# Sending the last eight weight chunks singly, and the last one in two halves

**Profiler page.** One profiled execution on the slowest core, in us unless ns is written; L12 is line 12 of the kernel. 1 busy time (PEld: TensorE's weight loads), 2 busy tenths in 40 slices (PEclk: granted clock), 3 DMA queues, 4 the chain that ended last, 5 costly groups with the idle time before them and its releaser, 6 DMA issues.

```text
span 498.8 us, 11309 instructions; the slowest of 8 cores (447.1 to 498.8 us)
## 1 busy us (share of the span) xinstructions
PE 477.7 (96%) x5227; PEld 181.0 (36%) x5227; DVE 373.6 (75%) x283; ACT 49.4 (10%) x123; POOL 16.7 (3%) x29
## 2 busy tenths in 40 slices
PE   3969999999999999999999999999999999999995
PEld 3533346656533333333333333334443333322221
DVE  1047903799979249839969939969699799999943
ACT  4012012400110131010001010000000100000002
POOL 3001112000100000000000000000000000000000
PEclk9989999999999999999999999999999999999999
DMA  7999999999999998999999999999999999999951
GB/s 275 409 433 423 346 346 428 423 428 411 410 431 426 427 361 335 423 432 426 427 430 423 426 428 426 424 425 423 424 428 426 425 426 430 428 423 426 430 242 63
DMA packets 16318, 199.46 MB, mean 400 GB/s; under 512 B 2043, under 2 KB 2253, under 8 KB 3328
## 3 DMA queue, kind: packets, MB, share of 16 engines
q1 hardware_dynamic: 15120, 195.57, 94.0%
q0 software_dynamic: 1008, 2.96, 1.6%
q10 hardware_dynamic: 144, 0.22, 0.1%
HBM read 197.50 MB, written 1.50 MB: 399 GB/s over the span
## 4 chain that ended last, share of the span: by engine, by line
PE 74%; DMA 11%; DVE 8%; issue 6%; SPq 1%; ACT 0%; DVEq 0%
PE ps L645 62%; DMA ring<-in_weights 11%; DVE part_b L937 7%; PE ps L665 3%; PE ps L609 3%; PE ps L568 2%; PE ps L669 1%; SPq L369 1%; PE ps L822 0%; PE ps L679 0%; PE ps L806 0%; PE ps L811 0%; PE ps L784 0%; PE ps L680 0%; DVE zg L917 0%
## 5 line engine op out<-in xcount | busy, mean ns | idle before, releaser
L645 PE MATMUL ps<-ring,xf 128*32 128x512 f32 (+1 forms) x1976 | 197.3, 557 | 0.0
L645 PEld LDWEIGHTS ps<-ring,xf 128*32 128x32 f32 x1976 | 63.4, 110 | 127.4 <-issue 127.4
L645 PE MATMUL ps<-ring,h_op 128*32 128x512 f32 x896 | 99.0, 593 | 3.5 <-DMA ring<-in_weights 3.5
L645 PE MATMUL ps<-ring,xt 128*32 128x256 f32 x1440 | 84.1, 389 | 4.6 <-DMA ring<-in_weights 4.6
L937 DVE SCALAR_TENSOR_TENSOR part_b<-ring,h_op,part_b 128x2048 f32<-128x2048 f32 x38 | 86.2, 2342 | 0.3 <-DMA ring<-in_weights 0.3
L937 DVE SCALAR_TENSOR_TENSOR part_a<-ring,xf,part_a 128x2048 f32<-128x2048 f32 (+1 forms) x36 | 75.3, 2164 | 0.0
L937 DVE SCALAR_TENSOR_TENSOR part_b<-ring,xf,part_b 128x2048 f32<-128x2048 f32 (+1 forms) x34 | 70.9, 2157 | 0.0
L645 PEld LDWEIGHTS ps<-ring,xt 128*32 128x32 f32 x1440 | 46.2, 112 | 38.5 <-DMA ring<-in_weights 5.6
L645 PEld LDWEIGHTS ps<-ring,h_op 128*32 128x32 f32 x896 | 28.0, 110 | 71.1 <-issue 60.0
L645 PE MATMUL ps<-ring,mix 128*32 128x512 f32 x336 | 37.2, 593 | 0.0
L937 DVE SCALAR_TENSOR_TENSOR xt<-ring,xt 128x1024 f32<-128x1024 f32 x22 | 26.7, 1269 | 0.0
(11 more groups left out here) (156 smaller groups left out, 203.6 us busy)
## 6 DMA issues: line engine op xcount, KB each, us to landing
ring<-in_weights SPq DMA_DIRECT2D x76, 2048.0 KB, 16.4
ring<-in_narrow SPq DMA_DIRECT2D x16, 1536.0 KB, 12.2
ring<-in_weights SPq DMA_DIRECT2D x8, 1024.0 KB, 14.9
x_p<-in_x_prev SPq DMA_DIRECT2D x1, 1024.0 KB, 19.3
x_q<-in_x_in SPq DMA_DIRECT2D x1, 768.0 KB, 5.1
bias<-bias_rows POOLq DMA_DIRECT2D x2, 384.0 KB, 12.4
gain<-in_gains POOLq DMA_DIRECT2D x1, 768.0 KB, 21.6
out_y_q<-y_sb SPq DMA_DIRECT2D x3, 256.0 KB, 2.1
```

Of the source, the lines that this page charges most:

```text
L645: mm = nc.tensor.matmul(acc(s_, g)[GN * j:GN * j + GN], operand(s_, g, k), slot_of(c)[:, at:at + n], start=opens, stop=k == last and not ( ...
```

**Timings so far.**

| what | value |
| --- | --- |
| time, median of 3 runs | 500.88 us (500.27 to 500.9) |
| the profiled execution's own time | 500.79 us |
| its span, slowest core (3) | 498.8 us |
| other working cores | 496.8 to 497.2 us |
| PE busy | 477.7 us (96%) |
| DVE busy | 373.6 us (75%) |
| weights by the one hardware queue | 195.57 MB, 94.0% of 16 engines |
| DMA rate, 400 to 420 us | 426 GB/s, share 1.01 |
| granted TensorE clock, 400 to 490 us | 1.00 |
| DMA rate, 480 to 485 us | 131 GB/s |

**Task.**

```python
def rms_norm(x, g):
    xf = x.astype(jnp.float32)
    y = xf * lax.rsqrt(jnp.mean(xf * xf, axis=-1, keepdims=True) + RMS_EPS)
    return (y * g.astype(jnp.float32)).astype(x.dtype)

def swiglu(x, wg, wu, wd):
    return (jax.nn.silu(x @ wg) * (x @ wu)) @ wd
...
        hp = hp + rms_norm(swiglu(rms_norm(hp, norm_pre_ffn[l]), w_gate[l], w_up[l], w_down[l]),
                           norm_post_ffn[l])
```

**Modification.** The single transfers at the end become eight (chunks 184 to 191) in place of two (190 and 191). Chunk 191 is sent in two halves: its columns are rearranged on the host so that the first half of the memory holds the first 256 of each quarter's 512 columns; each half has a semaphore. TensorE does the first half for A, B and C, then the second for A and B, the sum of A's squares, and the second half for C, with matmuls of 256 columns.

```diff
-SINGLE_FIRST, SINGLE_LAST = 6, 2
+SINGLE_FIRST, SINGLE_LAST = 6, 8
...
+        landed_rest = sem("landed_rest")
...
+                    if c == CHUNKS - 1:
+                        size //= 2
+                        sp.dma_start(ring[:, at:at + size], rows[i // 2, :, from_:from_ + size]).then_inc(landed[c % RING], 16)
+                        sp.dma_start(ring[:, at + size:at + n], rows[i // 2, :, from_ + size:from_ + n]).then_inc(landed_rest, 16)
+                        break
...
+            def last_products(half, groups):
+
+                c, n = CHUNKS - 1, WIDTH[S_DOWN] // 2
+                if half:
+                    pe.wait_ge(landed_rest, 16)
+                else:
+                    pe.wait_ge(landed[c % RING], landed_by(c))
+                for g in groups:
+                    for j in range(QUADS):
+                        at = (half * QUADS + j) * n
+                        mm = nc.tensor.matmul(acc(S_DOWN, g)[GN * j:GN * j + GN, half * n:half * n + n], operand(S_DOWN, g, FT - 1),
+                                              slot_of(c)[:, at:at + n], start=False, stop=half == 1)
+                    if half and g < C:
+                        mm.then_inc(early_done, 1)
+                    if half and g == C:
+                        mm.then_inc(chunk_used, 1)
...
-                products(CHUNKS - 1, (A,))
-                products(CHUNKS - 1, (B,))
+                last_products(0, OWNS)
+                last_products(1, (A, B))
                 sum_squares(N_Y, Y_SUM[A], A)
-                products(CHUNKS - 1, (C,))
+                last_products(1, (C,))
...
+    weights[-1, :, SLOT:] = weights[-1, :, SLOT:].reshape(P, QUADS, 2, -1).transpose(0, 2, 1, 3).reshape(P, SLOT)
```

**Outcome.** Change in run time: -0.25%.

The changed kernel takes 499.86 us as the median of 14 runs (497.95 to 500.35), and the kernel before, timed beside it, 500.83 us (500.27 to 501.31). The ratio is 0.9975 with a 95% interval of 0.9967 to 0.9984, which makes it faster by about 1.2 us; the difference of the two medians is 0.97 us. Its profiled execution ran with a span of 498.4 us on core 5, the slowest; the other working cores had 496.4 to 497.4 us.

The account below looks back on a forecast made before the run. The prediction took weight transfers to set the pace until the last pair, then TensorE's own work. An earlier start (-2.45 us) and the halves' cost (+0.95) summed to -1.5 us, giving 499.4 us, range 498.3 to 500.8.

Parts of the forecast that it names:

- the two opposing causes: At the kernel's end: starting on the last pair's first chunk wins 2.45 us; splitting the last chunk gives back 0.95 us.
- The main cause: At the last pair, TensorE starts on the first chunk once it lands, about 477.5, moving the last stretch 2.45 us forward.
- The step that failed: At the last pair's first landing, TensorE has finished the chunk before (landed 475.05, 1.8 us of matmuls), so 2.45 us are won.
- The halves: On the last chunk: they win nothing, landing 484.9 against TensorE's arrival near 487.2, and cost 0.95 us as group A ends later.
- narrower matmuls: On the last chunk: 48 matmuls of 256 columns take 2.77 us against 2.6, part of the halves' cost.
- The fold and VectorE's sums: Before the fold: VectorE's last sums end at 479.66, ahead of the fold near 481.8, so they don't hold it.
- The way to slower: At the end, singles move at 369 GB/s, 2.84 us per 1 MB: 0.5 us won, 0.95 lost, 501.3 us; slower's chance 0.07.

**Why the prediction was right, and where it was wrong.**

The forecast was 499.4 us, 1.5 us less than before, within 498.3 to 500.8; the kernel takes 499.86 us beside 500.83, ratio 0.9975. The direction and the two opposing causes hold. The size came out nearer than its terms deserve: two of them were mis-sized, and one was not foreseen.

**The main cause.** The kernel is faster because single transfers of 1 MB let TensorE work on a chunk while the next one lands. Before, a pair landed every 4.90 us and cost TensorE 4.30, and it waited in each. With the last eight chunks sent singly there is no wait for a transfer behind 465.54 us, and the stretch from the start of chunk 182 (of the last pair that still goes as one) to the fold of VectorE's sums falls from 19.00 to 17.19 us. With the singles alone (the last chunk whole) it is 17.19 us too, and that kernel takes 499.04 us beside 500.7. The Trainium skill, DMA: Bandwidth & Descriptors, section Why a DMA increments its semaphore by 16 and not by 1, says that a transfer's engines finish independently and that only the full count means that all of it has landed. By that rule the first chunk of a pair can't be used ahead of the second, and the traces agree: matmuls start at 4.90 us intervals with pairs.

**The step that failed: when the first chunk of the last pair lands, TensorE "is done with the chunk before", so all of the 2.45 us are won.** This left out that TensorE enters the singles behind. The last pair to go as one (182, 183) lands whole at 465.5; it costs 4.30 us, and chunk 184 lands after 2.45. That is a backlog of 1.85 us, and each further pair works off 4.90 - 4.30 = 0.60. At chunk 188 it is still 1.85 - 2 x 0.60 = 0.65 us, so 2.45 - 0.65 = 1.80 us are won; 1.81 was measured. The count of single transfers shows it, with the last chunk whole: with four the stretch is 18.41 us (0.59 won), with eight 17.19 (1.81 won), and with twelve TensorE waits for transfers again, at chunk 188 on all four working cores, with 1.90 to 2.15 us won. The forecast took the landing time of the chunk ahead for the time at which TensorE would start on it.

**The halves: right in kind, the size a little off.** The forecast was that they win nothing, as the last chunk has landed long before TensorE comes to it, and that they cost 0.95 us, since A ends after four half groups. With the last chunk in halves and only two single transfers, as before, the kernel was slower: 501.51 us beside 500.7, with no wait for a transfer ahead of the last chunk. A's squares started 0.87 us later behind the fold (7.13 us in place of 6.26); 0.08 us of it came back, as VectorE's chain ran 5.56 us in place of 5.64. So 0.79 us was given back. The forecast had put part of it down to narrower matmuls (2.77 us for 48 of them against 2.6 for as many columns at full width). The runs don't bear this out: with the singles kept and both halves of a group done together, the same narrow matmuls brought A's squares to 6.27 us behind the fold, and the kernel to 498.63 us. It is the order alone.

**The fold and VectorE's sums: right.** The forecast was that VectorE's last sums, which TensorE folds in, would not hold up the earlier fold, and they did not. VectorE's last two began at 475.45 and took 4.62 us, to 480.07, and the fold began at 482.73.

**The way to slower: its cause is there, but small.** The forecast feared 2.84 us for a single transfer of 1 MB, from the 369 GB/s of the kernel's first stretch, where six went so. That rate is the mean of 2 to 22 us and misleads: from 2 to 4 us it was 47 GB/s, and from 5 to 22 us 413. With twelve single transfers nine chunks landed at 2.48 to 2.51 us each, against 2.45 in pairs. In the kernel as changed TensorE waits for none of them, so this is hidden. The Trainium skill, DMA: Bandwidth & Descriptors, section Bandwidth, measures a DMA of 1 MB, issued from GpSimd, at 341 GB/s and one of 16 MB at 425. Here 1 MB pieces queued behind each other moved at 418 to 423 GB/s (1.049 MB in 2.51 or 2.48 us) and pairs at 428, so the measurement decides: single transfers lost 1 to 2.5% of the rate here, and not the fifth that lies between the page's two figures.

**What was not foreseen: the last stretch.** From VectorE's last instruction to the end of the span it took 3.0 us, and 2.6 before, on all four working cores (2.96 to 3.02 and 2.56 to 2.62). The last of the three stores landed 2.4 us after its issue in place of 2.1. The DMA view of 490 to 499.5 us, core 5 of the kernel after, shows one packet of an instruction queue beside the stores:

```profile
DMA packets 433, 0.79 MB, mean 84 GB/s; under 512 B 48, under 2 KB 48, under 8 KB 432
## 3 DMA queue, kind: packets, MB, share of 16 engines
q1 hardware_dynamic: 432, 0.79, 21.7%
q14 instruction: 1, 0.01, 0.2%
```

By narrower windows it moves at 497.3 us, between the last store's issue (495.5) and its landing. The kernel before has such a packet too, but at 498.5 to 500.5 us, after the span of each core has ended. Of the kernels with one part of the change altered, the one with both halves of a group done together has it within the last store, which also takes 2.4 us, and a stretch of 3.0. But with eight single transfers alone it moves only after the span's end and the store takes 2.1, and the stretch is still 2.9; in the others it comes later or not at all, and they take 2.5 to 2.6. So the packet may delay the last store, which is not shown, and it does not account for the whole. The cause stays open; what the runs show is that all three kernels with eight single transfers have the longer stretch, and those with two, four or twelve have not.

**How much of the total was luck.** The forecast put the gain 0.64 us too high and the cost 0.16 too high, and had nothing for the last stretch. The parts add up to -1.81 + 0.79 + 0.4 = -0.6 us, and not to -1.5. The spans of the two profiled cores differ by 0.4 us (498.4 and 498.8), as the one after comes to chunk 182 0.25 us later. The medians differ by 0.97 us and the ratio says 1.2, which brings the result nearer to the forecast for a reason that the forecast doesn't contain. That reason is not settled. How late the latest core ends changes from run to run (the last section). If only runs are taken in which every working core ended by 496.9 us, the kernel after took 497.95, 498.17, 498.25 and 498.3 us and the kernel before, in three runs timed beside the experiments, 498.73, 498.8 and 498.89: the means are 0.64 us apart, near the sum of the parts. But that limit is a choice: with one at 497.4 us three more runs of the kernel before come in (499.09, 499.34 and 499.43), and the means are 0.88 us apart. None of the 14 runs of the kernel before that were timed beside the changed one was below 500.27 us, and four of the changed one's 14 were without a late core. Whether the change makes such runs likelier, or that was chance, the runs here don't settle.

**What to carry to other kernels.**

When transfers set the pace up to the last, send the last ones in smaller pieces, but count in the backlog: at the switch the consumer is late by the work of a large piece less the landing of a small one, and each further piece works off only the difference of the two rates. Here that was 0.6 us per 2 MB of the 2.45 us to be had, so the backlog of 1.85 us takes 3.1 pairs, and the switch has to come some four pairs ahead of the point where the consumer sets the pace. Splitting a piece that has landed before it is wanted wins nothing, and if it delays the first of several results that feed a serial tail, the tail ends later; keep each result's parts together.

**What the runs showed of the hardware that was not expected.**

- Working cores that do the same work end some 2 us apart, and the time is that of the latest of four. In the 14 runs of the kernel after, the cores' spans fall into two groups, 495.6 to 496.9 us and 497.2 to 498.5; the four runs with all cores in the first took 497.95 to 498.3 us, and the ten others 499.4 to 500.35. In the kernel before, timed beside the experiments, the spans of nearly all runs are spread from 496.2 to 499.8 us with no such gap. In the traces the lateness is there early. Before, cores 1 and 3 start to fold the key and value sums at 65.03 and 66.31 us, and the last fold at 482.59 and 484.29; after, cores 1 and 5 are at 64.81 and 66.73, and at 480.82 and 482.73. Its cause stays open. An end that is shorter by 1 us is seen through this only in the median of many runs, or in stretches of the trace.
- Matmuls of 256 columns with 32-row tiles cost just half of those of 512: with both halves of a group done together, A's two half groups took as long as the one full group (6.27 us from the fold to A's squares against 6.26).
